# Attention on TensorE: a projection block spread over three key tiles instead of two, its copies one tile later, transposes behind the products

## The diff under test

A block's eight units stand behind the products of its first three tiles as 3, 3 and 2 instead of 4 and 4 on the first two. VectorE's copies of the block come one tile later in its program. The transposes of a finished group stand behind the products of their tile instead of ahead of them; that tile has no projection units, before or after.

```diff
         for T in range(640):
             if T + 2 < 640:
                 scores(T + 2)
+            products(T)
+            h, b, q = blk_at(T)
+            if q < 3 and (h or b >= UPF):
+                project(h, b, 3 * q, min(3 * q + 3, 8))
             hm = closing_at(T, 10)
             if hm is not None:
                 flip(hm)
-            products(T)
-            h, b, q = blk_at(T)
-            if q < 2 and (h or b >= UPF):
-                project(h, b, 4 * q, 4 * q + 4)
         flip(31)
```

```diff
             h, b, q = blk_at(g)
-            if q == 2 and (h or b >= UPF):
+            if q == 3 and (h or b >= UPF):
                 drain(h, b)
             if hm is not None:
                 close1(hm)
```

## The computation

```python
def one_block(args):
    qb, start = args
    ...
    bias = -slopes[:, None, None] * dist.astype(f32)
    s = jnp.einsum('bhmqd,bhmkd->bhmqk', qb, k) + bias[None, :, None]
    s = jnp.where(causal, s, -jnp.inf)
    p = jax.nn.softmax(s, axis=-1)
    a = p[:, :, 0] - lam_full * p[:, :, 1]
    return jnp.einsum('bhqk,bhkd->bhqd', a, vf)
...
o = head_rms(o) * (1.0 - lam_init)
o = o.reshape(B, S, DA_V_WIDTH) * norm_g.astype(f32)
```

## Where the time went without the edit

| | |
|---|---|
| time, median of 3 runs | 2205.92 us (2203.43 to 2426.19) |
| the profiled execution | 2205.92 us, span 2204.6 us |
| spans of the 8 cores | 2185.1 to 2204.6 us |
| TensorE busy, whole span | 1918.9 us, 87% |
| ScalarE busy | 1025.1 us, 46% |
| VectorE busy | 937.3 us, 43% |
| between 700 and 900 us (attention): TensorE, ScalarE, VectorE busy | 186.46, 132.27, 89.05 of 200 us |
| exponentials (L986) | 640, mean 895 ns |
| products (L941) | 4352, 349.2 us |
| granted TensorE clock from 700 to 900 us | 1.00 |

### Its profile

The page is one execution under the profiler, slowest core; times in us unless marked ns, Lnnn a source line. Parts: engine busy times, 40 slices in busy tenths (PEclk is TensorE's granted clock), DMA queues, the critical chain, the costliest instruction groups (busy, mean ns, idle before and its releaser), DMA issues.

```text
span 2204.6 us, 45479 instructions; the slowest of 8 cores (2185.1 to 2204.6 us)
## 1 busy us (share of the span) xinstructions
PE 1918.9 (87%) x15401; PEld 1206.8 (55%) x15586; DVE 937.3 (43%) x1849; ACT 1025.1 (46%) x1705; POOL 493.7 (22%) x768
## 2 busy tenths in 40 slices
PE   2689889868999898989999996999957699999996
PEld 2567667655666666766666764444423244444442
DVE  4668778755453535353535442122225021121225
ACT  4646556544767666766666665211114211111133
POOL 4534445341010101010000001233200323323230
PEclk9999999989999999999999998999979799999999
DMA  9600211012010101010101002444243622222002
GB/s 245 152 2 2 30 13 20 2 22 29 2 17 2 17 2 17 2 17 2 16 5 14 2 2 17 42 39 39 20 115 95 115 39 39 39 39 39 1 35 118
DMA packets 98908, 80.51 MB, mean 37 GB/s; under 512 B 71512, under 2 KB 80472, under 8 KB 98648
## 3 DMA queue, kind: packets, MB, share of 16 engines
q0 software_dynamic: 87920, 40.69, 15.4%
q1 hardware_dynamic: 10768, 36.91, 5.1%
HBM read 109.88 MB, written 8.39 MB: 54 GB/s over the span
## 4 chain that ended last, share of the span: by engine, by line
PE 73%; DVE 10%; issue 6%; DMA 4%; ACT 3%; POOL 2%; DVEq 1%; SPq 0%; ACTq 0%; POOLq 0%
PE psum L1348 10%; PE psum L1337 10%; PE psum L1154 10%; PE psum L941 9%; PE psum L920 9%; PE psum L901 5%; PE psum L898 5%; PE psum L491 3%; PE psum L478 3%; PE psum L903 3%; DVE big L687 2%; PE psum L514 2%; PE psum L1226 2%; ACT big L986 1%; DMA big<-xl 1%
## 5 line engine op out<-in xcount | busy, mean ns | idle before, releaser
L986 ACT ACTIVATE big<-psum 128x1024 bf16<-128x1024 f32 (+3 forms) x640 | 558.2, 895 | 277.9 <-PE psum L920 161.1
L941 PE MATMUL psum<-big 128*128 128x129 bf16 x4352 | 349.2, 220 | 0.3 <-ACT big L986 0.3
L941 PEld LDWEIGHTS psum<-big 128*128 128x128 bf16 x4352 | 290.7, 98 | 103.4 <-issue 1.1
L920 PE MATMUL psum<-big 128*128 128x512 bf16 (+3 forms) x1160 | 319.8, 343 | 29.1 <-ACT big L986 23.1
L1337 PE MATMUL psum<-big 128*128 128x512 bf16 x1003 | 222.0, 381 | 20.8 <-DMA big<-w 19.7
L1348 PE MATMUL psum<-big 128*128 128x512 bf16 x1004 | 222.3, 379 | 18.4 <-DVE big L1377 8.7
L1377 DVE TENSOR_TENSOR big<-psum,big 128x512 f32<-128x512 f32 x128 | 87.0, 689 | 354.6 <-PE psum L1348 354.6
L1154 PE MATMUL psum<-big 128*128 128x512 bf16 x1008 | 225.1, 383 | 12.4 <-DMA big<-w_in 11.3
L1359 ACT ACTIVATE big<-psum 128x512 f32<-128x512 f32 x128 | 76.5, 597 | 338.2 <-PE psum L1337 334.2
L1337 PEld LDWEIGHTS psum<-big 128*128 128x128 bf16 x1024 | 100.5, 98 | 141.6 <-issue 21.9
L1348 PEld LDWEIGHTS psum<-big 128*128 128x128 bf16 x1024 | 99.1, 98 | 141.7 <-issue 24.3
(11 more groups left out here) (159 smaller groups left out, 2404.8 us busy)
## 6 DMA issues: line engine op xcount, KB each, us to landing
big<-xl SPq DMA_DIRECT2D x48, 512.0 KB, 8.1
big<-w POOLq DMA_DIRECT2D x8, 2048.0 KB, 13.6
big<-w_in POOLq DMA_DIRECT2D x48, 256.0 KB, 5.8
out<-big SPq DMA_DIRECT2D x16, 512.0 KB, 2.6
big<-w_in POOLq DMA_DIRECT2D x8, 512.0 KB, 12.1
big<-vb SPq DMA_DIRECT2D x5, 512.0 KB, 6.5
big<-w_a POOLq DMA_DIRECT2D x8, 256.0 KB, 6.4
big<-w_m POOLq DMA_DIRECT2D x8, 256.0 KB, 6.7
```

The source lines that it names most:

```text
L920: ins = e.matmul(bk[:, c0:512], lhsT=KTx[:, i * 128:(i + 1) * 128], rhs=QTx[:, m * 512 + c0:(m + 1) * 512], start=True, stop=True)
L941: ins = e.matmul(oreg(a, u), lhsT=Pb[T % 3][:, a, u * 128:(u + 1) * 128], rhs=Vg[:, i, 0:129], start=(i == 0 and (u == 0 or (u == 3 and a ...
L986: t_e.on(e.activation(out=Pb[T % 3][:, :, c0:512], in_=psum[:, 2 * (T % 2):2 * (T % 2) + 2, c0:512], func=AF.Exp, scale=0.125))
```

## Expected

The prediction took TensorE to set the pace in the attention stage. Its terms, -14 -5 +12 +4 = -3 us, gave 2203 us, within 2192 to 2216 us, with chance 0.98 of staying within 2%.

## Timing with the edit

New time over old: 1.0037, so close to no change.

The kernel with the change takes 2214.31 us (median of 8 runs, lowest 2210.84) against 2205.78 us before. The ratio is 1.0037 with a 95% interval of 1.0025 to 1.0049: slower by 0.4%, some 8 us. The profiled execution took 2212.81 us, its span is 2211.5 us, and the page has TensorE busy for 1929.8 us, ScalarE for 1030.4 us and VectorE for 936.9 us.

A forecast was written before the change was run, and what follows sets the result against it.

The forecast's parts named there:

- TensorE sets the pace, and spreading the work can only take waits away: Attention stage: over four tiles TensorE needs 5.3 us, ScalarE 4.1 us, so 3, 3, 2, 0 can only remove TensorE's waits.
- 14 us saved of 22.7 us of waits on the exponential: TensorE's exponential waits: VectorE's closing chain ends sooner and the block's third share fills short tiles; 14 us saved of 22.7.
- The first reason given: VectorE's closing chain, which ScalarE waits for, ends sooner with the block's copy behind the first closing part.
- 5 us saved of 9.2 us on the copy of the transposes: Where two closings lie eight tiles apart, the transposes' copy has one VectorE part less ahead; about 5 us saved of 9.2.
- 12 us more for the transposes: Block's end to transposes: work in between falls from 1.31 to 0.88 us against 1.82 us taken; 12 us more.
- Some 4 us more for the next block's wait: Next block: 1.76 us of work ahead against 1.82 us, less near the diagonal; some 4 us more.
- the strongest way to slower: Near the diagonal, short tiles make the next block wait over 0.5 us for copies, and exponential waits stay; about 2218 us.

## Afterwards

### Why the prediction was wrong

The prediction was 2203 us, a gain of 3 us, with 2192 to 2216 us as the range. Measured was 2214.31 us against 2205.78 us: within the range, but a loss of 8 us where a small gain was forecast.

**The main cause.** Spreading a projection block over three tiles makes it end one tile later, and the next user of its PSUM bank, the next block or a group's transposes, comes too soon and waits for VectorE's copies. Bank 7 serves every block, and every ten tiles past a group's end the transposes too. From the block's end to the next matmul in the bank it takes about 1.8 us: 0.17 us until VectorE starts, 0.68 and 0.69 us for the two copies of a key or query block, and 0.26 us until TensorE starts. Before, TensorE had more attention work to do in that time: a whole tile more ahead of the next block, and 0.43 us more ahead of the transposes. With the spread put back to 4 and 4 and all else of the change kept, the kernel took 2191.7 us, 1% less than with the change; over 740 us of the attention stage (560 to 1300 us, seven of its eight heads) the next block's wait for the copies was then 6.2 us instead of 19.7, and the transposes' 8.0 us instead of 23.2.

Point by point:

- *TensorE sets the pace, and spreading the work can only take waits away.* The first half held: TensorE is busy for 691 to 700 of 740 us. The second held for the waits on the exponential alone. It compared the two engines' work over four tiles (5.3 us and 4.1 us) and left out that the spread shortens the time that VectorE has for the bank before TensorE needs it again.
- *14 us saved of 22.7 us of waits on the exponential.* The direction held. The 22.7 us, from 440 to 1325 us, came from a core with missing matmul records; core 2, which has them all, shows 15.6 us there and 12.9 us in the 740 us, of which 10.5 went; waits too short for the list went too (below). The first reason given, that the closing chain ends sooner, held: with the copies alone placed one tile later the kernel took 2197.3 us, 0.5% less than before, and ScalarE's wait for the closing chain fell from 17.4 to 4.3 us in the 740 us.
- *5 us saved of 9.2 us on the copy of the transposes.* It was 7.5 us, for the reason given: with the copies alone one tile later this wait left the list.
- *12 us more for the transposes.* Right: 10.5 us over seven heads, 12 us over eight. The arithmetic was that of the measured row: 1.8 us needed, and 0.88 us of work in between instead of 1.31 us.
- *Some 4 us more for the next block's wait.* This is the step that failed. It rose from 1.7 to 19.7 us over seven heads. The prediction compared 1.76 us of work with 1.82 us needed and put nearly nothing on the tiles near the diagonal. There the last tiles of a group cover one or two of the four query blocks, and their work is a fraction; the listed waits stand there. It named this as the strongest way to slower, with 2218 us, where the exponential's waits stay as well, and gave it too little weight. The first half of that came true and the second didn't. For full tiles too the comparison was short: the 1.76 us run from the end of one group of matmuls to the end of another, but the next group can start some 0.16 us before that end, so 1.60 us stand against 1.82. In full tiles of after the next block started 0.23 us late (819.71 us, core 0, 0.26 us after the copy's end).

How short the time is there is seen in the timeline of after, core 0, at the end of a group: start us, us, engine, what, idle time before it.

```profile
757.86 0.59 PE L901 MATMUL psum<-big 128*128 128x512 bf16 x2
...
758.40 0.39 PE L941 MATMUL psum<-big 128*128 128x129 bf16 x4
...
758.63 0.68 DVE L1016 CAST big<-psum 64x512 bf16<-64x512 f32 x1 [3.22 <-PE psum L920]
...
759.06 0.28 PE L941 MATMUL psum<-big 128*128 128x129 bf16 x2
...
759.35 0.69 DVE L1017 CAST big<-psum 64x512 bf16<-64x512 f32 x1
...
760.29 0.83 PE L898 MATMUL psum<-big 128*128 128x128 bf16 x12 [0.95 <-DVE big L1017]
```

The block's last two units start at 757.86 and the copies at 758.63. Between the units and the next block stand products of four and of two matmuls instead of eight, and TensorE stands 0.95 us. The head that this row belongs to has five such waits: 0.95, 0.39, 0.23, 0.84 and 0.48 us, 2.9 us together, where the kernel before has one of 0.23 us.

That TensorE has to stand still there, though it would write other work than VectorE reads, is a matter of the bank: the Trainium skill, PSUM — Partial Sum Buffer, section "PSUM bank collisions raise a hardware error", says that two engines must not access one bank on the same partitions at once and that semaphores have to keep them apart. No run here let them meet; the trace agrees in that the matmul behind L1017 starts 0.25 us after its end (760.29 against 760.04), which the kernel's semaphore makes it do.

The copies' length could have been had from a page too: by the Trainium skill, VectorE: DVE Perf Modes, section "The TRN2 errata — SBUF-src ops pay a fixed extra latency per instruction", a copy from PSUM to SBUF takes 120 cycles and one per element, an estimate of 0.66 us for 512 elements. The trace has 0.68 to 0.69 us.

The sum with the listed terms is -10.5 -7.5 +10.5 +18.0 = +10.5 us over seven heads, near the 9.0 us by which TensorE's idle time rose there. It leaves out waits that no list has. The timeline of the kernel before, core 2, shows one, on a tile behind the two without projection:

```profile
816.16 0.61 PE L941 MATMUL psum<-big 128*128 128x129 bf16 x8
816.48 2.94 ACT L986 ACTIVATE big<-psum 128x1024 bf16<-128x1024 f32 x3 [0.73 <-PE psum L920]
...
816.62 0.59 PE L920 MATMUL psum<-big 128*128 128x512 bf16 x2
...
817.05 0.62 PE L941 MATMUL psum<-big 128*128 128x129 bf16 x8
...
817.64 0.59 PE L920 MATMUL psum<-big 128*128 128x512 bf16 x2
```

The scores at 816.62 start 0.15 us before the modelled end of the products ahead of them (816.77), as in the other rows without a wait. The scores at 817.64 start 0.03 us before it (817.67), some 0.13 us late, some 0.2 us after the first of three exponentials that stand back to back. The list counts only the time in which no matmul is shown, so it has nothing for such a start, and is some 0.16 us short for each wait that it does have. An estimate from the timelines adds up, over the 740 us, by how much the groups of matmuls start late against that overlap of 0.16 us. The table has us, and in brackets how many starts; what each waited for is told by the order of the program.

| | before | with the change | the change with 4 and 4 units |
|---|---|---|---|
| scores (behind an exponential) | 28.7 (91) | 4.0 (13) | 18.1 (93) |
| transposes and projections (behind a VectorE copy) | 31.0 (42) | 62.8 (109) | 27.1 (63) |
| together | 59.7 | 66.8 | 45.2 |

The change adds 7.1 us in this count, 8 us over eight heads, which is what the kernel lost; with 4 and 4 units it takes away 14.5 us, 17 us over eight heads, where the measured gain was 15 us. So the thought behind the spread was not empty: the spread by itself takes 14 us of waits on the exponential away, most of them too short for the list. It adds 36 us of waits for the copies. Both sides of the predicted sum were too small (-14 us for the exponential and +11 us at the bank over eight heads; in this count -25 and +32 us over seven), and that the time still lies within the range is in part luck.

### What to carry to other kernels

Before background work is spread more evenly over a pipeline, measure the time from its last instruction to the next user of its buffer (here copy, signals and all, 1.8 us) and compare it with the work left in between at the *shortest* tiles, not at the mean one: where only one buffer exists, as here, evenness is paid for out of that slack. Take a change of several parts apart: here two parts gained 15 us and the third cost 23 us, and the whole looked like a small loss. Check that the core whose waits are summed has all its matmul records, and compare cores that have them. And look for starts that are a little late in the timeline: the kernel before had 77 waits of scores that no list shows, 13.5 us together.

### What the runs showed of the hardware

- A VectorE copy of 64 partitions by 512 float32 from PSUM takes 0.68 to 0.69 us, as much as one of 128 partitions by 512 (0.69 us, L1012). A key or query block, copied in two halves of 64 partitions, so holds the bank twice as long as a value block.
- Missing matmul records inflate a waits list where matmuls waited for the exponential: the page's core of the kernel before, with 185 records missing, has 19.1 us for the scores where cores with all records have 12.9 us, while its waits on VectorE agree to 0.1 us.
- In an unbroken row a group of matmuls starts 0.15 to 0.16 us before the modelled end of the one ahead (816.62 against 816.77 us in the kernel before), so a wait shorter than that shows no idle time of TensorE.
- From the end of a VectorE copy to the start of the matmul that waits for it in the same bank it is 0.26 us (741.40 to 741.66 us), and from a block's last matmul to the copy 0.17 us (739.83 to 740.00 us).
- Changing between projection and attention matmuls cost nothing that the chain shows: 0.22 us a unit, whether two, three or four stand together.
